# GpSimd's requests for expert rows, written out, with each group's indices copied one group ahead

## The chip, the cores and the metric

The kernel runs on one core of a Trainium2 chip. The metric is device time in microseconds for one execution of the whole program; the median of the runs shown stands for a kernel. TensorE is called PE, VectorE DVE, ScalarE ACT, GpSimd POOL and SyncE SP.

## The reference, cut to what matters

A two-layer decoder trunk over 256 tokens of 1024 features. Each layer mixes the tokens (a convolution, an RWKV and a sparse-attention group of heads, then a shared output product) and then passes them through an expert mixer, which the change is about:

```python
def chunk(hc):                                   # 128 tokens
    ...
    v1, i1 = lax.top_k(s1, 16); v2, i2 = lax.top_k(s2, 16)      # 8 heads
    sc, ci = lax.top_k(cand, 16)                 # cand: sums of all 16 x 16 pairs
    e = take(i1, ci // 16) * 128 + take(i2, ci % 16)            # expert numbers
    gw = jax.nn.softmax(sc, axis=-1)
    hid = jnp.einsum('chkd,cd->chk', u[e], hc)   # one row of u for each token and choice
    act = jax.nn.gelu(hid, approximate=False) * gw
    return jnp.einsum('chk,chkd->cd', act, v[e]) # one row of v for each token and choice
```

Each token chooses 8 x 16 = 128 of 16,384 experts. For each choice a row of `peer_u` and a row of `peer_v`, 1024 float32 or 4 KB each, is fetched from memory.

## The kernel before, in words

Tokens lie on the 128 partitions, in two tiles of 128 (t = 0 and 1). The 128 choices of a tile are taken in groups of eight (`GROUP`), so a layer has 32 groups (`NG`), 16 a tile. One *request* is one indirect DMA of POOL (line 507): it reads one column of indices from `idx_cur` and fetches 128 rows of 4 KB, one for each token. A group g has eight requests for u and eight for v.

Rows land in two rings of eight slots (`u_ring`, `v_ring`), slot k for the k-th request of a group. POOL asks for the u rows of group g alternating with the v rows of group g-1: u(g,0), v(g-1,0), u(g,1), v(g-1,1), and so on. Ahead of each request POOL waits until that slot has been used (`u_used`, `v_used`) with `gate` (line 310), which is a wait followed by an increment of a semaphore of its own.

DVE takes a dot product of each landed u row with the token (line 1223), writes it to `hid` and counts `u_used`. After eight of them ACT applies the gelu (line 779), DVE multiplies by the weights (line 1232), and ACT turns each weight into a diagonal matrix (line 785). PE multiplies that by the landed v row, adding in PSUM (line 1716), and counts `v_used`.

The indices of all groups stand in `idx_all`. DVE writes them as it chooses (`choose`, lines 1170 to 1206), two groups at a time, in between the dots of the first tile: `choose(0, h + 1)`, dots of group 2h, `choose(1, h)`, dots of group 2h + 1. `choice_ready` counts the groups whose indices stand. PE computes key scores for those choices in between too. In the second tile (groups 16 to 31) nothing is left to choose, and DVE, PE and ACT run loops over the groups.

`fetch_indices` (line 510) copies eight columns into one of three places (`NIDX`) in `idx_cur`, counts `idx_ready`, and waits for that count. It does so at the head of a group, in front of the group's first request. Groups 0 and 1 are written out; groups 2 to 31 are a `Fori` loop of ten rounds of three groups, in which waits and the copy's address are computed in registers. In the loop the copy also waits until all v rows of the group that last used its place have been used (line 532). Eight v requests for group 31 end the stage; PE finishes, DVE adds the result to x, and all engines meet at a barrier before the next layer.

Of the kernel before, what the change touches and what calls it, by code (L numbers as in the profile page):

```python
# [22 lines left out]
GROUP = 8  # L23
RING = GROUP
NIDX = 3
# [59 lines left out]
def build_trunk(nc, a, out):  # L85
# [9 lines left out]
    NG = T * TG  # L95

    u_rows = a["peer_u"].rearrange("l e d -> (l e) d")
    v_rows = a["peer_v"].rearrange("l e d -> (l e) d")

    with ExitStack() as ctx:  # L100
# [47 lines left out]
        idx_all = sb("idx_all", NG * GROUP, I32)  # L148
        idx_cur = sb("idx_cur", NIDX * GROUP, I32)
# [30 lines left out]
        u_ring = cut(scratch, 0, RING, D)  # L180
        v_ring = cut(scratch, RING * D, RING, D)
# [51 lines left out]
        u_landed = [sem(f"u_landed{i}") for i in range(RING)]  # L233
        v_landed = [sem(f"v_landed{i}") for i in range(RING)]
# [75 lines left out]
        def gate(eng, name, s, value):  # L310

            eng.wait_ge(s, value)
            eng.sem_inc(turns[name], 1)
# [50 lines left out]
        for l in range(DEPTH):  # L364
            with nc.Block() as block:
# [91 lines left out]
                @block.gpsimd  # L457
                def _(pool):
                    for v in (prw[:, :, 0:1], upad[:, :, 0:TAPS - 1], hidv, pc, zk[:, 2, :], zv[:, 2, :], ST):
                        pool.memset(v, 0.0).then_inc(zeros_set, 1)  # L460
                    s = Steps(pool, pool_steps)

                    def select(view, op, fill, base, pattern, cm):
                        s.then(pool.affine_select(out=view, in_=view, compare_op=op, fill=fill, base=base,
                                                  pattern=pattern, channel_multiplier=cm))


                    for t_, v in ((heads1, 1.0), (restart, 1.0), (causal_b, 0.0), (cmask_b, 0.0), (strict, 1.0),
                                  (incl, 1.0), (levels, 0.0), (heads_mean, 1.0 / HD), (any_cmp, 1.0)):
                        s.did(pool.memset(t_[:, :], v))  # L470
                    lv = levels[:, :].rearrange("p (l t) -> p l t", l=6)
                    halves = []
                    for i in range(6):
                        b = 1 << i
                        halves.append(lv[:, i, :].rearrange("p (n h b) -> p n h b", h=2, b=b)[:, :, 1, :])
                    s.wait()
                    s.did(pool.memset(restart[:, :].rearrange("p (c t) -> p c t", t=HD)[:, :, 0:1], 0.0))
                    for h_ in halves:
                        s.did(pool.memset(h_, 1.0))
                    s.then(pool.iota(iota_j[:, :], pattern=[[1, TOPK]], base=0, channel_multiplier=0,  # L480
                                     allow_small_or_imprecise_dtypes=True))

                    select(causal_b[:, :], ALU.is_ge, NEG, 0, [[-1, P]], 1)
                    cm3 = cmask_b[:, :].rearrange("p (t n) -> p t n", t=T)
                    select(cm3, ALU.is_ge, NEG, -(CMP_BLOCK - 1), [[P, T], [-CMP_STRIDE, 16]], 1)

                    s.then(pool.memset(cm3[:, :, N_C:16], NEG))
                    select(any_cmp[:, :], ALU.is_ge, 0.0, -(CMP_BLOCK - 1), [[P, T]], 1)
                    for m, base in ((strict, -1), (incl, 0)):
                        v = m[:, :].rearrange("p (c t) -> p c t", c=2)  # L490
                        select(v, ALU.is_ge, 0.0, base, [[HD, 2], [1, HD]], -1)
                        select(v, ALU.is_ge, 0.0, 0, [[-HD, 2], [0, HD]], 1)
                    for m in (heads1, heads_mean):
                        v = m[:, :].rearrange("p (c t) -> p c t", c=2)
                        select(v, ALU.is_ge, 0.0, 0, [[-HD, 2], [0, HD]], 1)
                        select(v, ALU.is_ge, 0.0, HD - 1, [[HD, 2], [0, HD]], -1)
                    for i, h_ in enumerate(halves):
                        b = 1 << i
                        n = P // (2 * b)
                        select(h_, ALU.is_ge, 0.0, 0, [[-2 * b, n], [0, b]], 1)  # L500
                        select(h_, ALU.is_ge, 0.0, b - 1, [[2 * b, n], [0, b]], -1)
                    pool.sem_inc(masks_set, 1)
                    def gather(table, ring, landed, used, b, k, n):

                        gate(pool, "pool", used, n + 1)
                        at = idx_cur[:, b * GROUP + k:b * GROUP + k + 1]
                        pool.indirect_dma_start(ring[:, k, :], None, table,  # L507
                                                bass.IndirectOffsetOnAxis(ap=at, axis=0)).then_inc(landed[k], 16)

                    def fetch_indices(b, g):  # L510

                        gate(pool, "pool", choice_ready, g + 1)
                        pool.tensor_copy(idx_cur[:, b * GROUP:(b + 1) * GROUP],  # L513
                                         idx_all[:, bass.ds(g * GROUP, GROUP)]).then_inc(idx_ready, 1)
                        gate(pool, "pool", idx_ready, g + 1)

                    for g in range(2):
                        fetch_indices(g, g)
                        for k in range(GROUP):
                            if g == 0 and k == 4:  # L520

                                pool.wait_ge(streamed, B_PEER + 2)
                                pool.sem_inc(turns["pool"], 1)
                            gather(u_rows, u_ring, u_landed, u_used, g, k, g * GROUP + k)
                            if g:
                                gather(v_rows, v_ring, v_landed, v_used, 0, k, k)
                    with pool.Fori(0, (NG - 2) // NIDX) as i:
                        for m in range(NIDX):
                            g = NIDX * i + (2 + m)
                            b = (2 + m) % NIDX  # L530

                            gate(pool, "pool", v_used, GROUP * (g - NIDX + 1) + RING)
                            fetch_indices(b, g)
                            for k in range(GROUP):
                                gather(u_rows, u_ring, u_landed, u_used, b, k, GROUP * g + k)
                                gather(v_rows, v_ring, v_landed, v_used, (b + NIDX - 1) % NIDX, k,
                                       GROUP * (g - 1) + k)
                    for k in range(GROUP):
                        gather(v_rows, v_ring, v_landed, v_used, (NG - 1) % NIDX, k, GROUP * (NG - 1) + k)


                @block.scalar
# [1302 lines left out]
```

## Time and profile before

| | us |
|---|---|
| runs shown, median of 3 | 2230.96 (2222.03 to 2239.04) |
| profiled execution, its own time | 2232.37 |
| its span in the trace | 2230.6 |
| PE busy | 1727.7 (77%) |
| DVE busy | 1325.4 (59%) |
| POOL busy | 1171.4 (53%), 1196 instructions |
| ACT busy | 445.0 (20%) |
| POOL's requests, u and v, 512 each | 548.2 and 576.5 |
| DMA, software queue (POOL's requests) | 536.94 MB, 65.1% of 16 engines' span |

An engine's busy time is a sum over the whole span, and stages differ. The trace's idle time stands in square brackets behind an instruction, with what ended it: another instruction's signal, a DMA's landing, or "issue", when nothing that the profile shows was waited for. DMA share is the mean busy share of 16 DMA engines. Times in timelines and windows count from the span's start. The first layer's expert stage runs from about 346 us, its first copy, to about 1111, the second layer's from about 1463 to about 2220. What is called the first half below is the first tile's part, what is called the second half the second tile's.

### The profile page before, as it was taken

Reading aid. Unit: us, or ns where it says so; the run is one execution under the profiler, and the core shown is the slowest. Engines: PE = TensorE matmul, PEld = TensorE weight load, DVE = VectorE, ACT = ScalarE, POOL = GpSimd, SP = SyncE. Lnnn points to the kernel's source line nnn. Section 1 sums busy time; section 2 is a strip of 40 time slices with the busy share of each in tenths; the row PEclk is TensorE's granted clock in tenths of the full one; section 3 lists DMA queues with packets and bytes.
Section 4 is the critical chain, followed back from the end, with each engine's and each line's share of the span. In section 5 each row is a group of like instructions: output and inputs, shape, how many; then the busy total and the mean of one; then the engine's idle time right before and its main releaser. Section 6 shows DMA issues by size and latency. Waiting matters only on the chain. (4 is left out here: it accounts for less than half of the span.)

```text
span 2230.6 us, 20941 instructions
## 1 busy us (share of the span) xinstructions
PE 1727.7 (77%) x5841; PEld 917.8 (41%) x5841; DVE 1325.4 (59%) x3030; ACT 445.0 (20%) x1028; POOL 1171.4 (53%) x1196
## 2 busy tenths in 40 slices
PE   5999986788776677667779999868887666776776
PEld 3887654344322222222248876534433222222222
DVE  4945558788885444444359555577788754444443
ACT  1132231212122111111111332211222211111111
POOL 2000005777777777777520000067777777777774
PEclk9978998999999999999979799989999999999999
DMA  8650237999999999999887402479999999999997
GB/s 307 241 197 1 76 109 265 336 364 355 346 365 345 348 390 371 352 360 367 299 318 252 156 1 79 151 266 358 351 349 361 361 349 355 365 367 364 366 364 272
DMA packets 210027, 646.66 MB, mean 290 GB/s; under 512 B 19012, under 2 KB 30624, under 8 KB 209952
## 3 DMA queue, kind: packets, MB, share of 16 engines
q0 software_dynamic: 147456, 536.94, 65.1%
q1 hardware_dynamic: 62496, 108.78, 13.9%
q8 instruction: 40, 0.66, 0.1%
q14 instruction: 35, 0.29, 0.0%
HBM read 644.59 MB, written 1.05 MB: 289 GB/s over the span
## 5 line engine op out<-in xcount | busy, mean ns | idle before, releaser
L1716 PE MATMUL bank<-scratch,nsa 128*128 128x512 f32 x2048 | 1017.4, 627 | 409.9 <-DMA scratch<-in_peer_v_dram,idx_cur 349.9
L1223 DVE CUSTOM_DVE_ANT_0 scratch<-scratch,tok 128x1024 f32<-128x1024 f32 x512 | 616.4, 1224 | 501.1 <-DMA scratch<-in_peer_u_dram,idx_cur 497.3
L1716 PEld LDWEIGHTS bank<-scratch,nsa 128*128 128x128 f32 x2048 | 364.6, 195 | 1053.5 <-issue 506.6
L507 POOL DMA_INDIRECT scratch<-in_peer_v_dram,idx_cur x512 | 576.5, 1126 | 156.1 <-issue 135.1
L507 POOL DMA_INDIRECT scratch<-in_peer_u_dram,idx_cur x512 | 548.2, 1071 | 208.3 <-issue 116.0
L785 ACT ACTIVATE nsa<-ident,act_w 128x128 f32<-128x128 f32 x512 | 205.4, 401 | 1081.8 <-PE bank L1716 1054.5
L513 POOL COPY idx_cur<-idx_all 128x8 int32 (+1 forms) x64 | 20.3, 317 | 647.1 <-DVEq L1206 646.8
L1323 PE MATMUL bank<-hT,wring 128*128 128x256 f32 x640 | 144.1, 388 | 0.2 <-DMA wring<-in_w_in_dram 0.2
L1323 PEld LDWEIGHTS bank<-hT,wring 128*128 128x128 f32 x640 | 124.7, 195 | 18.9 <-issue 1.0
L1293 PE MATMUL bank<-wring,cT 128*128 128x512 f32 x72 | 40.5, 697 | 30.2 <-DMA wring<-in_ada_w_dram 30.2
L1665 PE MATMUL bank<-wring,mixT 128*128 128x512 f32 x128 | 56.3, 595 | 5.4 <-DVE mixT L1122 3.7
L1461 PE MATMUL bank<-scratch 128*128 128x128 f32 x448 | 57.3, 287 | 0.6 <-DVE scratch L1032 0.6
L1689 PE MATMUL bank<-hT,wring 128*128 128x256 f32 x256 | 56.6, 379 | 0.0
L1461 PEld LDWEIGHTS bank<-scratch 128*128 128x128 f32 x448 | 54.6, 201 | 2.4 <-issue 2.4
L1689 PEld LDWEIGHTS bank<-hT,wring 128*128 128x128 f32 x256 | 48.1, 191 | 6.2
L692 ACT ACTIVATE tok<-bank,stat 128x128 f32<-128x128 f32 (+1 forms) x64 | 26.4, 416 | 111.7 <-DVE stat L1082 111.7
L887 DVE SCALAR_TENSOR_TENSOR conv<-conv,cols_p 128x256 f32<-128x256 f32 x120 | 47.7, 478 | 0.0
L846 DVE SCALAR_TENSOR_TENSOR tok<-scratch,cT,tok 128x512 f32<-128x512 f32 x56 | 42.1, 752 | 2.0
L779 ACT ACTIVATE gel<-hid 128x8 f32<-128x8 f32 x64 | 13.4, 209 | 147.4 <-DVE hid L1223 147.3
L1223 DVE DVE_READ_ACCUMULATOR2_ANT hid<- 128x1 f32 x512 | 42.0, 82 | 0.0
L1570 PE MATMUL bank<-nsa 64*128 64x256 f32 (+1 forms) x128 | 39.9, 393 | 0.0
L1082 DVE TENSOR_REDUCE stat<-bank 128x2 f32<-128x256 f32 (+1 forms) x32 | 17.8, 557 | 36.7 <-PE bank L1572 36.4
(314 smaller groups left out, 1574.6 us busy)
## 6 DMA issues: line engine op xcount, KB each, us to landing
wring<-in_ada_w_dram SPq DMA_DIRECT2D x24, 1024.0 KB, 7.4
scratch<-in_ada_w_dram SPq DMA_DIRECT2D x24, 1024.0 KB, 10.6
wring<-in_w_in_dram SPq DMA_DIRECT2D x20, 1024.0 KB, 7.3
wring<-in_w_out_dram SPq DMA_DIRECT2D x8, 1024.0 KB, 6.2
wring<-in_peer_wq_dram SPq DMA_DIRECT2D x8, 1024.0 KB, 6.3
scratch<-in_peer_u_dram,idx_cur POOLq DMA_INDIRECT x512, 6.2
scratch<-in_peer_v_dram,idx_cur POOLq DMA_INDIRECT x512, 6.2
scratch<-in_peer_wq_dram SPq DMA_DIRECT2D x4, 1024.0 KB, 7.1
```

The source lines that it names most:

```text
L507: pool.indirect_dma_start(ring[:, k, :], None, table, bass.IndirectOffsetOnAxis(ap=at, axis=0)).then_inc(landed[k], 16)
L785: act.activation(diag[k % 2], ident[:, :], ACT.Copy, scale=act_w[:, b * GROUP + k:b * GROUP + k + 1])\
L846: ins = stt(out=total, in0=weights(i, k), scalar=cT[:, k:k + 1], in1=total, op0=ALU.mult, op1=ALU.add)
L887: ins = stt(out=cval[:, i, :], in0=win, scalar=col(row), in1=cval[:, i, :], op0=ALU.mult, op1=ALU.add)
L1223: dve.tensor_tensor_reduce(out=row, in0=row, in1=tok3[:, t, :], scale=1.0, scalar=0.0, op0=ALU.mult, op1=ALU.add, accum_out=hid[:, b * GRO ...
L1293: ins = mm(to[:, :], cT[:, k:k + 1].to_broadcast([P, P]), weights(i, k), start=(k == 0), stop=False)
L1323: ins = mm(bank[n % 4][:, i * SEQ:(i + 1) * SEQ], weights(ch, k)[:, cols], hT3[:, k, :], start=(k == 0), stop=(k == KC - 1))
L1461: ins = mm(bank[b + j][:, (u % 4) * P:(u % 4 + 1) * P], lhs[:, u, :], rhs[:, u, :] if rhs is not None else ident[:, :], start=True, stop=True)
L1570: mm(bank[k % 2][:, b * n:(b + 1) * n], qT[rows, h // 2, t * P:(t + 1) * P], keys[rows, h // 4, 0:n], start=True, stop=False, skip_group_c ...
L1665: ins = mm(bank[n - B_OUT][:, :], mix3[:, k, t * P:(t + 1) * P], weights(CH_OUT + i, k), start=(k == 4), stop=(k == 3))
L1689: ins = mm(bank[2 + h % 2][:, j * SEQ + t0:j * SEQ + t1], weights(CH_PEER + h // 2, k)[:, c0:c0 + P], hT3[:, k, t0:t1], start=(k == 0), st ...
L1716: ins = mm(bank[2 * t + c][:, :], diag[k % 2], v_ring[:, k, c * 512:(c + 1) * 512], start=False, stop=False, skip_group_check=True)
```

## The change

The loop over groups 2 to 31 is gone; all requests of all 32 groups are written out with constant waits and addresses. `gate` is no longer used on POOL: each request has a plain wait. `copy_indices(g + 1)` stands behind the last u request of group g and in front of the last v request of that group, and waits for the choice and, from g = 3 on, for the uses of v rows as before. The wait for the copied indices stands at the head of the group that uses them. The order of the requests, the rings, the places in `idx_cur` and all other engines are the same.

```diff
--- before.py
+++ after.py
@@ -500,43 +500,38 @@
                         select(h_, ALU.is_ge, 0.0, 0, [[-2 * b, n], [0, b]], 1)
                         select(h_, ALU.is_ge, 0.0, b - 1, [[2 * b, n], [0, b]], -1)
                     pool.sem_inc(masks_set, 1)
-                    def gather(table, ring, landed, used, b, k, n):
-
-                        gate(pool, "pool", used, n + 1)
-                        at = idx_cur[:, b * GROUP + k:b * GROUP + k + 1]
+                    def gather(table, ring, landed, used, g, k):
+
+                        pool.wait_ge(used, GROUP * g + k + 1)
+                        at = (g % NIDX) * GROUP + k
                         pool.indirect_dma_start(ring[:, k, :], None, table,
-                                                bass.IndirectOffsetOnAxis(ap=at, axis=0)).then_inc(landed[k], 16)
-
-                    def fetch_indices(b, g):
-
-                        gate(pool, "pool", choice_ready, g + 1)
-                        pool.tensor_copy(idx_cur[:, b * GROUP:(b + 1) * GROUP],
-                                         idx_all[:, bass.ds(g * GROUP, GROUP)]).then_inc(idx_ready, 1)
-                        gate(pool, "pool", idx_ready, g + 1)
-
-                    for g in range(2):
-                        fetch_indices(g, g)
+                                                bass.IndirectOffsetOnAxis(ap=idx_cur[:, at:at + 1], axis=0))\
+                            .then_inc(landed[k], 16)
+
+                    def copy_indices(g):
+
+                        pool.wait_ge(choice_ready, g + 1)
+                        if g >= NIDX:
+                            pool.wait_ge(v_used, GROUP * (g - NIDX + 1) + RING)
+                        at = (g % NIDX) * GROUP
+                        pool.tensor_copy(idx_cur[:, at:at + GROUP], idx_all[:, g * GROUP:(g + 1) * GROUP])\
+                            .then_inc(idx_ready, 1)
+
+                    copy_indices(0)
+                    for g in range(NG):
+                        pool.wait_ge(idx_ready, g + 1)
                         for k in range(GROUP):
                             if g == 0 and k == 4:
 
                                 pool.wait_ge(streamed, B_PEER + 2)
-                                pool.sem_inc(turns["pool"], 1)
-                            gather(u_rows, u_ring, u_landed, u_used, g, k, g * GROUP + k)
+                            gather(u_rows, u_ring, u_landed, u_used, g, k)
+
+                            if k == GROUP - 1 and g < NG - 1:
+                                copy_indices(g + 1)
                             if g:
-                                gather(v_rows, v_ring, v_landed, v_used, 0, k, k)
-                    with pool.Fori(0, (NG - 2) // NIDX) as i:
-                        for m in range(NIDX):
-                            g = NIDX * i + (2 + m)
-                            b = (2 + m) % NIDX
-
-                            gate(pool, "pool", v_used, GROUP * (g - NIDX + 1) + RING)
-                            fetch_indices(b, g)
-                            for k in range(GROUP):
-                                gather(u_rows, u_ring, u_landed, u_used, b, k, GROUP * g + k)
-                                gather(v_rows, v_ring, v_landed, v_used, (b + NIDX - 1) % NIDX, k,
-                                       GROUP * (g - 1) + k)
+                                gather(v_rows, v_ring, v_landed, v_used, g - 1, k)
                     for k in range(GROUP):
-                        gather(v_rows, v_ring, v_landed, v_used, (NG - 1) % NIDX, k, GROUP * (NG - 1) + k)
+                        gather(v_rows, v_ring, v_landed, v_used, NG - 1, k)
 
 
                 @block.scalar
```

## Rows read from the trace of the kernel before

**Rows 1.** The page's 40 slices: busy tenths of POOL.

```profile
POOL 2000005777777777777520000067777777777774
```

**Rows 2.** Waits of POOL, 387 to 1098 us: total, times, longest.

```profile
POOL scratch L507 <- issue: 119.2, 391, 0.3
POOL scratch L507 <- POOL idx_cur L513: 25.3, 26, 1.0
POOL scratch L507 <- PE bank L1716: 24.0, 70, 1.0
```

**Rows 3.** The index copy's line in 380:735 and 735:1100: count, durations, first and last start.

```profile
L513 POOL COPY idx_cur<-idx_all x15: 194/205/800, 388.1 to 722.2; 128x8 int32 x15
...
L513 POOL COPY idx_cur<-idx_all x15: 194/199/551, 744.7 to 1066.9; 128x8 int32 x15
```

**Rows 4.** Timeline of POOL at a boundary: start, length, operation, idle before.

```profile
743.80 0.94 POOL L507 DMA_INDIRECT scratch<-in_peer_v_dram,idx_cur  x1 [0.31 <-issue]
744.74 0.40 POOL L513 COPY idx_cur<-idx_all 128x8 int32 x1
746.11 0.96 POOL L507 DMA_INDIRECT scratch<-in_peer_u_dram,idx_cur  x1 [0.97 <-POOL idx_cur L513]
```

**Rows 5.** Groups by line on POOL, 387:735, then 735:1098: busy, mean ns.

```profile
L507 POOL DMA_INDIRECT scratch<-in_peer_v_dram,idx_cur x117 | 134.0, 1146 | 35.7 <-issue 34.1 <-PE bank L1716 1.5
L507 POOL DMA_INDIRECT scratch<-in_peer_u_dram,idx_cur x116 | 127.9, 1103 | 45.4 <-issue 26.2 <-POOL idx_cur L513 10.7 <-PE bank L1716 8.5
L513 POOL COPY idx_cur<-idx_all 128x8 int32 x15 | 4.8, 322 | 0.0
...
L507 POOL DMA_INDIRECT scratch<-in_peer_v_dram,idx_cur x130 | 140.6, 1081 | 39.6 <-issue 31.7 <-PE bank L1716 7.9
L507 POOL DMA_INDIRECT scratch<-in_peer_u_dram,idx_cur x124 | 131.2, 1058 | 47.8 <-issue 27.1 <-POOL idx_cur L513 14.6 <-PE bank L1716 6.1
```

**Rows 6.** Timeline of DVE and POOL in the second half.

```profile
939.35 1.23 DVE L1223 CUSTOM_DVE_ANT_0 scratch<-scratch,tok 128x1024 f32<-128x1024 f32 x1 [2.20 <-DMA scratch<-in_peer_u_dram,idx_cur]
939.50 1.88 POOL L507 DMA_INDIRECT scratch<-in_peer_u_dram,idx_cur  x1 [0.31 <-PE bank L1716]
...
949.10 0.94 POOL L507 DMA_INDIRECT scratch<-in_peer_u_dram,idx_cur  x1 [0.30 <-issue]
```

**Rows 7.** Timeline of DVE and POOL in the first half.

```profile
501.95 1.23 DVE L1223 CUSTOM_DVE_ANT_0 scratch<-scratch,tok 128x1024 f32<-128x1024 f32 x1 [0.19 <-DVE idx_all L1204]
...
506.59 1.99 POOL L507 DMA_INDIRECT scratch<-in_peer_v_dram,idx_cur  x1 [0.30 <-issue]
...
509.93 0.96 POOL L507 DMA_INDIRECT scratch<-in_peer_u_dram,idx_cur  x1 [0.97 <-PE bank L1716]
```

**Rows 8.** Windows: engines' busy times, PE clock, DMA share, GB/s.

```profile
387.00:735.00 348.00, 267.93 (x675) 120.30 (x674) 259.98 (x729) 74.47 (x160) 266.80 (x248) 0.97 0.95 350
735.00:1098.00 363.00, 251.79 (x512) 87.44 (x511) 160.41 (x271) 54.34 (x143) 275.72 (x269) 0.99 0.98 366
...
948.00:958.00 10.00, 6.42 (x15) 2.22 (x13) 3.87 (x7) 1.41 (x4) 7.48 (x8) 1.00 0.96 343
...
854.00:864.00 10.00, 7.57 (x17) 2.63 (x16) 5.10 (x9) 1.44 (x5) 7.42 (x8) 1.00 1.03 411
```

**Rows 9.** Timeline of POOL at the stage's start.

```profile
348.73 0.94 POOL L507 DMA_INDIRECT scratch<-in_peer_u_dram,idx_cur  x1 [0.30 <-issue]
...
362.96 1.16 POOL L507 DMA_INDIRECT scratch<-in_peer_u_dram,idx_cur  x1 [5.60 <-DVE hid L1223]
```

**Rows 10.** The page's DMA queues: packets, MB, share.

```profile
q8 instruction: 40, 0.66, 0.1%
```

**Rows 11.** The page's DMA issues: count, us to landing.

```profile
scratch<-in_peer_u_dram,idx_cur POOLq DMA_INDIRECT x512, 6.2
```

**Rows 12.** Timeline of POOL, two copies in a row.

```profile
951.32 0.20 POOL L513 COPY idx_cur<-idx_all 128x8 int32 x1
...
976.44 0.20 POOL L513 COPY idx_cur<-idx_all 128x8 int32 x1
```

## The prediction

> **What bounds the kernel now.** I read the profile from the coarse to the fine. The 40 slices first: each layer ends in a long stretch in which POOL stands at 7 of 10 without a break [rows 1]. That is the expert stage, and the DMA engines are nearly always busy in it too (below), so either they or GpSimd's requests set its pace. Then the waits of POOL in the first such stretch: of 487 pauses none is longer than 1.0 us, and nearly all are the same 0.3 us with no releaser ("issue") or with a PE release that had come just before [rows 2]. POOL never stands waiting for a free ring slot. It is itself the queue that never rests: 16 requests, a copy of indices, 16 requests again. The line of the copy gives the length of a group: 15 copies from 388.1 to 722.2 us are 14 groups of 23.86 us, and 15 from 744.7 to 1066.9 are 14 of 23.01 [rows 3]. The second layer does the same once more.
>
> The boundary between two groups shows what the change aims at: a request ends at 744.74, the copy takes 0.40 and POOL is then idle for 0.97 us before the next request, where any other request follows the last after 0.30 or 0.31 [rows 4]. The rest adds up. In the first half of the stretch a request takes 1.124 us on average (261.9 us over 233), in the second 1.070 (271.8 over 254) [rows 5]. With 0.30 behind each, 16 of them are 22.8 and 21.9 us; with 0.32 for the copy [rows 5] and the extra 0.67 the groups come to 23.8 and 22.9, against 23.86 and 23.01 measured. POOL's own chain fills the group without a gap.
>
> Why is the mean above 0.94? A request that starts while VectorE's dot product runs is held until it ends: one that started at 939.50, 0.15 after the dot's start, took 1.88 us, while one at 949.10 with no dot running took 0.94 [rows 6]. In the first half eight dots come in a row after VectorE's choosing, and requests then take 1.99 [rows 7]. So the lengthening belongs to the eight dots of a group, whose number the change leaves alone.
>
> Is DMA the real bound? Its share is 0.95 and 0.98 in the two halves, at 350 and 366 GB/s [rows 8]. A share near 1 would say full, but it is no measure of speed: in ten microseconds at share 1.03 the same engines moved 411 GB/s, in ten others at 0.96 only 343 [rows 8]. A group is 16 requests of 128 rows of 4 KB, 8.39 MB; at 411 GB/s that is 20.4 us, at 366 22.9. There is room, though not much. The Trainium skill, page "SBUF — State Buffer", section "Summary: rules for kernel authors", says to reckon about 358 GB/s for HBM to SBUF; by that estimate a group can't take less than 23.4 us and the change would bring nothing. The 411 GB/s window of this trace, with one core running, speaks against it as a ceiling.
>
> **The change, part by part.** (1) The copy moves from the front of group g+1 to behind the last u request of group g. It costs its 0.32 us as before. The stall behind it goes: the last v request is already queued and stands between copy and next group. That request takes at least 0.94 us after a 0.30 us pause, 1.24 us together, and the sequencer needs 0.97 us from the end of the copy to the start of the first request that depends on it, so that is covered with 0.27 us to spare. What remains behind the copy is the ordinary pause before a request. No row shows a request that follows a copy without waiting for it. Its bounds are 0 (the copy itself starts with no pause) and 0.97 [rows 4]; I take 0.30, the pause before every request that waits for nothing. Saved: 0.97 - 0.30 = 0.67 us a boundary. Boundaries that count are those of groups 2 to 31, 30 a layer; the copy for group 1 lies in front of a 5.60 us wait for VectorE's first dots and hides there before and after [rows 9]. 60 x 0.67 = 40.2 us.
>
> (2) The writing out. The loop's register arithmetic and the semaphore increment after each wait run on POOL's sequencer, and the first groups, which are written out already, have the same 0.30 pause as the loop's [rows 4, 9]. So the pause isn't theirs, and I take 0. From below: if the pause did shrink it would be at most 0.30 a request; I don't count it, since it stands in written-out requests too. From above: the code grows by some 480 requests a layer, which must be fetched. The whole program now fetches 0.66 MB by one queue in 40 packets and 0.1% of the DMA time [rows 10]; as bandwidth that is nothing. The Trainium skill, page "Runtime: NRT & Kernel Launch", section "Instruction fetch mechanics", says that sequential fetching is mostly hidden and a taken branch is what stalls; by it this term is 0 or a small gain.
>
> (3) New waits. The copy waits for every use of v group g-2, the same value for which the v request right behind it waits, so nothing queues behind it that didn't before. It also waits for the choice of group g+1, one request earlier than now. VectorE chooses a head ahead, before the dots of group g-1, and the last u request of group g needs a slot that those dots freed; only at group 16 does the choice come behind the dots of group 14. The copy there didn't wait before (no pause above 1.0 us [rows 2]) and now comes one request, 1.4 us, earlier: 0, within 2 us.
>
> (4) What is late next. With POOL faster, slots are wanted sooner. A u row lands 6.2 us after its issue [rows 11] and its dot takes 1.2, against a turn of 22.3 us. In the first half choosing holds the dots back: the first dot of one group began at 501.95 and its slot was wanted again at 509.93, 6.8 us after it ended [rows 7]. 0.67 us a group doesn't use that up, since VectorE isn't full there (260 of 348 us busy [rows 8]) and catches up in each group. Behind the stream nothing changes: the last requests, PE's last products and the barrier follow as before, so what POOL saves leaves the span.
>
> **Sum.** 2232.4 us for the profiled execution, 40.2 less is 2192.2. That execution is 1.4 us above the median of the runs shown, 2230.96, so I say 2191. Groups would be 23.2 and 22.3 us, at 361 and 376 GB/s, inside what the windows showed.
>
> **Rivals.**
> (a) DMA absorbs it. If the engines, 0.95 to 0.98 busy [rows 8], can't hold 376 GB/s on average, landings fall behind, dots come later and strike more requests, and POOL loses in longer requests what it gained. With half absorbed or more: saving 0 to 20 us, about 2222. For it: the share. Against: the 411 GB/s window, and POOL never shows a wait for DMA. The same time results if the sequencer doesn't run ahead and the 0.97 us only moves. The rule of 358 GB/s in the Trainium skill, cited above, names this case. Chance 0.16.
> (b) A deeper gain. The pause drains the queue of transfers in each group, after which landings come unevenly. Without it the second half could come three quarters of the way from its mean 366 to 411 GB/s [rows 8], 400, which is 21.0 us a group: 2.0 us less in 30 groups is 60, with 20 from the first half 80, so about 2151. For it: groups already differ; against: the dots hold requests whatever DMA does. Chance 0.14.
> (c) Slower: the beat with VectorE. In the second half a dot starts when a u row lands, and its place against the requests decides whether it holds one. One group went from 951.32 to 976.44, 25.1 us [rows 12]. The boundary pause shifts that beat once a group. If without it the stream stayed in the bad beat, 30 groups would take 2.1 us more than 23.0: +63 against -40 gives 2254. It decides once over 19 of the 30 groups change to it. A group of 25.1 is rare now and the copy still shifts the beat; chance 0.07. Exposed fetches of code would end on the same side; chance 0.03.
>
> **Chances and range.** Forecast (18 to 60 us saved, 2171 to 2213) 0.60, (b) 0.14, (a) 0.16, (c) and fetches 0.10. The lower end reaches into (b), and with the copy's pause at 0 (60 x 0.97 = 58 us) is at 2173; I put it at 2158. The upper end takes in the light cases of (a): 2217. Changes below 1%, 22 us, can't be told from none: the runs before alone spread from 2222 to 2239. Faster by over 1% means below 2209: nearly all of the forecast and (b), 0.73; within 1% 0.19; slower 0.08.
>
> **What would show it.** After each copy a POOL pause of 0.30 in place of 0.97, and none of 0.97 at the next u request; copies 23.2 us apart in the first half and 22.3 in the second; requests still 1.12 and 1.07 us on average; DMA at 361 and 376 GB/s. If the requests' mean rises by 0.04 (0.67/16) the gain is absorbed (a); if it falls, (b). New POOL waits for PE, VectorE or the choice longer than 1 us would make (3) or (4) wrong, and pauses of several us with no releaser would be fetches.

## The result, and the profile after

The changed kernel takes 2145.57 us (median of 4, 2136.03 to 2151.64) against 2226.49 (median of 4, 2220.34 to 2239.04) of the kernel before. The ratio is 0.9626, 95% interval 0.9565 to 0.9687: 3.7% faster, about 81 us. I had forecast 2191 us, 40 us less, and a range down to 2158. The way was right, the size half of what came. The profiled execution took 2149.9 us, its span is 2148.2; before it was 2232.37, so 82.5 us are to be explained. Medians here are of all executions of a kernel; ratios and their intervals leave out those more than 1.5% above its fastest.

The page of the changed kernel: 40 slices of POOL (busy tenths) and of GB/s, then the copies (busy us, mean ns of one, idle before).

```profile
POOL 2000003778778777777620000048778778777774
...
GB/s 301 245 227 1 69 52 231 350 373 350 364 374 352 371 367 365 402 410 410 401 262 264 227 1 79 81 251 361 362 374 355 355 372 357 406 409 410 410 410 280
...
L517 POOL COPY idx_cur<-idx_all 128x8 int32<-128x8 int32 x64 | 24.1, 377 | 642.7 <-DVEq L1201 642.5
```

POOL's slices in the expert stage now show 8s among the 7s that stood in [rows 1]: the same requests in less time. The copy takes 377 ns on average over all 64; before, the 15 of the first half took 322 [rows 5]. Single copies now take up to 1.27 us (below).

The copy's own line, in four windows: first layer's first and second half, then the second layer's.

```profile
L517 POOL COPY idx_cur<-idx_all x15: 194/368/711, 388.6 to 714.6; 128x8 int32<-128x8 int32 x15
...
L517 POOL COPY idx_cur<-idx_all x15: 194/205/1161, 736.9 to 1036.9; 128x8 int32<-128x8 int32 x15
...
L517 POOL COPY idx_cur<-idx_all x15: 205/387/1267, 1453.6 to 1778.2; 128x8 int32<-128x8 int32 x15
...
L517 POOL COPY idx_cur<-idx_all x15: 194/199/525, 1801.3 to 2091.5; 128x8 int32<-128x8 int32 x15
```

A line gives the count, the shortest, median and longest time in ns, and the first and last start; 15 copies are 14 groups. First halves: 326.0/14 = 23.29 and 23.19 us a group, against 23.86 before [rows 3]; the forecast was 23.2. Second halves: 300.0/14 = 21.43 and 290.2/14 = 20.73 us, against 23.01 [rows 3]; the forecast was 22.3. Most of the missing 40 us lies there.

POOL's requests by line, 387 to 711 us, then 711 to 1056.

```profile
L507 POOL DMA_INDIRECT scratch<-in_peer_v_dram,idx_cur x112 | 131.0, 1170 | 32.1 <-issue 26.5 <-PE bank L1711 5.6
L507 POOL DMA_INDIRECT scratch<-in_peer_u_dram,idx_cur x112 | 124.5, 1111 | 34.2 <-issue 34.2
...
L507 POOL DMA_INDIRECT scratch<-in_peer_u_dram,idx_cur x129 | 132.6, 1028 | 39.3 <-issue 35.7 <-PE bank L1711 3.7
L507 POOL DMA_INDIRECT scratch<-in_peer_v_dram,idx_cur x129 | 131.0, 1015 | 37.1 <-issue 30.7 <-PE bank L1711 6.4
```

In the first half a request takes 1.14 us on average, about as before (1.124 [rows 5]). In the second it takes 1.02, against 1.070. The forecast had held it fixed.

Windows: busy times of PE, PE's loads, DVE, ACT and POOL, PE's clock, DMA share, GB/s.

```profile
387.00:711.00 324.00, 253.80 (x652) 116.80 (x652) 253.27 (x715) 69.18 (x151) 257.95 (x238) 0.98 0.97 361
...
880.00:1040.00 160.00, 122.32 (x251) 42.38 (x250) 77.81 (x133) 26.77 (x70) 122.96 (x134) 1.00 1.03 410
1840.00:2100.00 260.00, 198.63 (x408) 68.67 (x406) 127.06 (x216) 43.28 (x114) 199.91 (x216) 1.00 1.03 410
```

From 880 us on, and in the second layer from 1840 on, the engines move 410 GB/s for 160 and 260 us without a break. Before, a window of ten microseconds did [rows 8]. The share is 1.03 against 0.98 [rows 8]: here it says little about speed.

What such a stretch looks like, on the timeline of POOL and DVE (start, length, operation, idle before):

```profile
973.20 0.94 POOL L507 DMA_INDIRECT scratch<-in_peer_v_dram,idx_cur  x1 [0.30 <-issue]
973.42 1.23 DVE L1218 CUSTOM_DVE_ANT_0 scratch<-scratch,tok 128x1024 f32<-128x1024 f32 x1 [1.33 <-DMA scratch<-in_peer_u_dram,idx_cur]
...
974.44 1.01 POOL L507 DMA_INDIRECT scratch<-in_peer_u_dram,idx_cur  x1 [0.30 <-issue]
...
975.46 0.19 POOL L517 COPY idx_cur<-idx_all 128x8 int32<-128x8 int32 x1
...
975.82 0.96 POOL L507 DMA_INDIRECT scratch<-in_peer_v_dram,idx_cur  x1 [0.16 <-issue]
975.98 1.22 DVE L1218 CUSTOM_DVE_ANT_0 scratch<-scratch,tok 128x1024 f32<-128x1024 f32 x1 [1.33 <-DMA scratch<-in_peer_u_dram,idx_cur]
...
977.09 0.94 POOL L507 DMA_INDIRECT scratch<-in_peer_u_dram,idx_cur  x1 [0.30 <-issue]
```

A v request starts, and 0.22 us later a u row has landed and its dot product begins, when the request is already under way and isn't held. The dot ends at 974.65, 0.21 us after the next u request has started, which is held for 0.07 us (1.01 against 0.94). Then the same again 2.56 us later. Two requests in 2.56 us is 1.28 us each, the 410 GB/s of the windows, and a group is 16 x 1.28 = 20.5 us. I read this as DMA setting the pace; POOL's own chain is hardly shorter here, and what tells them apart is the changed kernel with its dots from PSUM, below. The copy slips in front of a v request and shifts it by 0.06 us; the dot still begins behind the request's start. I call this the clean beat.

### The profile page after: what moved, and what is told of

It is laid out like the page before. It is cut to its first block and busy times, and to the rows that moved or that the text cites. A ratio compares the mean times of both kernels' runs of the same rounds, so it can differ in the third digit from the quotient of the medians.

```text
span 2148.2 us, 19029 instructions
## 1 busy us (share of the span) xinstructions
PE 1708.1 (80%) x5841; PEld 910.4 (42%) x5841; DVE 1325.4 (62%) x3030; ACT 444.3 (21%) x1028; POOL 1139.6 (53%) x1196
## 5 line engine op out<-in xcount | busy, mean ns | idle before, releaser
L1711 PE MATMUL bank<-scratch,nsa 128*128 128x512 f32 x2048 | 1000.7, 619 | 348.6 <-DMA scratch<-in_peer_v_dram,idx_cur 294.9
L507 POOL DMA_INDIRECT scratch<-in_peer_v_dram,idx_cur x512 | 545.6, 1066 | 147.5 <-issue 126.8
L517 POOL COPY idx_cur<-idx_all 128x8 int32<-128x8 int32 x64 | 24.1, 377 | 642.7 <-DVEq L1201 642.5
L1318 PEld LDWEIGHTS bank<-hT,wring 128*128 128x128 f32 x640 | 122.5, 192 | 20.5 <-DMA wring<-in_w_in_dram 2.9
L1288 PE MATMUL bank<-wring,cT 128*128 128x512 f32 x72 | 41.9, 719 | 30.9 <-DMA wring<-in_ada_w_dram 30.9
```

The lines of the kernel that those rows point to most:

```text
L507: pool.indirect_dma_start(ring[:, k, :], None, table, bass.IndirectOffsetOnAxis(ap=idx_cur[:, at:at + 1], axis=0))\
L1288: ins = mm(to[:, :], cT[:, k:k + 1].to_broadcast([P, P]), weights(i, k), start=(k == 0), stop=False)
L1318: ins = mm(bank[n % 4][:, i * SEQ:(i + 1) * SEQ], weights(ch, k)[:, cols], hT3[:, k, :], start=(k == 0), stop=(k == KC - 1))
L1711: ins = mm(bank[2 * t + c][:, :], diag[k % 2], v_ring[:, k, c * 512:(c + 1) * 512], start=False, stop=False, skip_group_check=True)
```

## The experiments

Two theories after the result. **Theory 1:** the pause at the boundary cost its own length and, beyond that, broke the clean beat once a group, after which dot products held requests until the beat was found again or the next pause came. **Theory 2** was a different rival each time: the written-out form, the transfers, or the mere length of a pause.

**The copy moved, the loop kept.** In the kernel before, the copy for group g+1 and its waits go in front of the last v request; only the wait for the copied indices stays at the head. The last three groups are written out, so that no copy follows the last.

```diff
+                    def group(g, b, first=False, last=False):
                         gate(pool, "pool", idx_ready, g + 1)
                         for k in range(GROUP):
...
+                            if k == GROUP - 1 and not last:
+                                fetch_indices((b + 1) % NIDX, g + 1)
```

> The loop over groups stays, with its registers and the increment behind each wait; only the copy of indices moves in front of the last v request of the group before. Theory 1 (the 0.97 us pause is the cause, twice: by itself, and because it breaks a steady beat of requests, landings and dot products, in which DMA sets the pace at 20.5 us a group): as the changed kernel, 2140 to 2155 us, second half reaching 20.5 us a group. Theory 2 (the written-out form matters, POOL's sequencer gets further ahead without register arithmetic): the greater part of the 80 us is missing, 2185 to 2226.

Measured: 2138.13 us, ratio 0.9594 (0.9518 to 0.967). The move alone gives all of the gain; writing out adds nothing to it. One of its four executions, the profiled one, took 2192.76 us, though the others took 2131.73 to 2140.39, and its granted clock, 0.954, is that of one of them. Its page's GB/s, and the copy's line in 735 to 1100 us:

```profile
GB/s 305 235 218 1 77 87 267 358 356 379 340 362 363 365 365 378 359 343 358 360 260 277 223 1 69 61 247 362 363 377 365 338 407 347 356 359 410 410 410 287
...
L515 POOL COPY idx_cur<-idx_all x14: 200/716/1248, 755.7 to 1059.4; 128x8 int32 x12, 128x8 int32<-128x8 int32 x2
```

In the first layer no slice reaches 410 GB/s: a group of the second half takes 303.7/13 = 23.4 us, no less than in the kernel before, and the median copy takes 0.72 us, since most copies there start while a dot runs. In the second layer 410 comes near the end. So the early copy makes the clean beat possible and doesn't force it: this execution missed it for a whole layer. Why it did isn't shown, and that it took about what I had forecast is chance: almost all of its gain came in the second layer.

**Written out, the copy at the head.**

```diff
-                    copy_indices(0)
                     for g in range(NG):
+                        copy_indices(g)
                         pool.wait_ge(idx_ready, g + 1)
...
-                            if k == GROUP - 1 and g < NG - 1:
-                                copy_indices(g + 1)
```

> All requests written out as in the changed kernel, but the copy stands at the head of its own group and is waited for at once, as before. Theory 1: as the kernel before, 2220 to 2235 us, pause of 0.97 us behind each copy, groups of 23.9 and 23.0 us. Theory 2: 2145 to 2190.

Measured: 2179.18 us, ratio 0.9789 (0.972 to 0.9857). The time lies in the range of Theory 2, and Theory 1 had the pause wrong. The timeline of POOL at a boundary, behind the last v request:

```profile
953.59 0.20 POOL L517 COPY idx_cur<-idx_all 128x8 int32<-128x8 int32 x1
954.07 0.96 POOL L507 DMA_INDIRECT scratch<-in_peer_u_dram,idx_cur  x1 [0.27 <-POOL idx_cur L517]
```

The request needs the copy and still follows it in 0.27 us, not 0.97 [rows 4]. So the pause isn't the time that a dependent request takes, as I had written. Something else that the written-out form dropped made it. In the second half, 735 to 1100 us:

```profile
L517 POOL COPY idx_cur<-idx_all x14: 194/199/558, 752.9 to 1041.9; 128x8 int32<-128x8 int32 x14
```

289.0/13 = 22.2 us a group: the pause is gone, the clean beat is not there.

**The same, with the increments back.** Each wait on POOL is again followed by an increment of a semaphore.

```diff
-                        pool.wait_ge(used, GROUP * g + k + 1)
+                        gate(pool, "pool", used, GROUP * g + k + 1)
...
-                        pool.wait_ge(idx_ready, g + 1)
+                        gate(pool, "pool", idx_ready, g + 1)
```

> Written out, copy at the head of its own group and waited for at once, and again an increment of a semaphore behind each of POOL's waits. The earlier kernel without these increments paused only 0.27 us behind each copy. Theory 1 (the increments, issued one by one between wait and request, make the pause 0.97 us; the loop's registers do not): 0.9 to 1.06 us behind each copy and 2220 to 2235 us, as the kernel before. Theory 2 (the loop's register arithmetic makes the pause): pause of 0.27 to 0.4 us and 2170 to 2190 us.

Measured: 2230.63 us (10 runs), ratio 0.9987 (0.9936 to 1.0039). The timeline at a boundary:

```profile
771.71 0.20 POOL L517 COPY idx_cur<-idx_all 128x8 int32<-128x8 int32 x1
772.81 0.96 POOL L507 DMA_INDIRECT scratch<-in_peer_u_dram,idx_cur  x1 [0.90 <-POOL idx_cur L517]
```

0.90 us, and the whole time of the kernel before, without any loop. The increments behind the waits made the pause; the loop's registers did not, except perhaps for the last 0.07 us. Taking them away is worth 51 us (2230.6 to 2179.2) as long as a wait for the copy stands at the head of the group. Where the copy is early, no gain from it can be seen, as the kept loop showed.

**The copy one request earlier, in front of a u request.**

```diff
+                            if k == GROUP - 1 and g < NG - 1:
+                                copy_indices(g + 1)
                             gather(u_rows, u_ring, u_landed, u_used, g, k)
-                            if k == GROUP - 1 and g < NG - 1:
-                                copy_indices(g + 1)
```

> The changed kernel with the copy one request earlier, in front of the last u request of the group instead of behind it; nothing waits for it sooner. Theory 1 (the beat: a copy in front of a u request shifts the requests into the running dot product, a copy in front of a v request doesn't): like the written-out kernel with the copy at the head, 2165 to 2185 us, second half at 22 to 22.5 us a group. Theory 2 (what counts is only how long POOL pauses behind the copy, and that is 0.16 us in either place): as the changed kernel, 2136 to 2152 us.

Measured: 2186.02 us, ratio 0.9771 (0.9683 to 0.986). One request's difference in place costs 40 us. POOL and DVE at such a copy, then the copy's line in the second half:

```profile
937.12 1.23 DVE L1218 CUSTOM_DVE_ANT_0 scratch<-scratch,tok 128x1024 f32<-128x1024 f32 x1 [1.32 <-DMA scratch<-in_peer_u_dram,idx_cur]
937.85 0.55 POOL L517 COPY idx_cur<-idx_all 128x8 int32<-128x8 int32 x1
...
938.56 0.97 POOL L507 DMA_INDIRECT scratch<-in_peer_u_dram,idx_cur  x1 [0.16 <-DVE hid L1218]
...
939.69 1.22 DVE L1218 CUSTOM_DVE_ANT_0 scratch<-scratch,tok 128x1024 f32<-128x1024 f32 x1 [1.33 <-DMA scratch<-in_peer_u_dram,idx_cur]
939.83 1.90 POOL L507 DMA_INDIRECT scratch<-in_peer_v_dram,idx_cur  x1 [0.30 <-issue]
```

```profile
L517 POOL COPY idx_cur<-idx_all x15: 196/207/561, 735.8 to 1048.0; 128x8 int32<-128x8 int32 x15
```

Here the copy falls into the dot (937.12 to 938.35), is itself held (0.55 against 0.19 us) and the u request starts after the dot's end. One request later the v request comes 0.14 us behind the start of the next dot and is held until that ends, 1.90 us. A group takes 312.2/14 = 22.3 us. The pause behind the copy is 0.16 us, as in the changed kernel, so its length is not what differs.

**A few heads only.** Groups 26 and 29 copy at their head and wait at once, all others as in the changed kernel.

```diff
+PAUSED = (26, 29)
...
+                        if g in PAUSED:
+                            copy_indices(g)
                         pool.wait_ge(idx_ready, g + 1)
```

> The changed kernel, but groups 26 and 29 of each layer copy their indices at their head and wait at once, 0.27 us; all others as in the changed kernel. Theory 1 (the copy in front of a u request throws the requests out of the steady beat, and finding back takes a while): groups of 20.5 us up to 25, then 21.5 to 25 us for one to several groups after 26 and 29. Theory 2 (only the time of the pause counts): groups 26 and 29 take 20.5 to 20.8 us and the others stay at 20.5.

Measured: 2169.68 us, one run. The copies for groups 24 to 28 of the first layer:

```profile
876.31 0.19 POOL L518 COPY idx_cur<-idx_all 128x8 int32<-128x8 int32 x1
...
896.79 0.20 POOL L518 COPY idx_cur<-idx_all 128x8 int32<-128x8 int32 x1
...
918.50 0.53 POOL L518 COPY idx_cur<-idx_all 128x8 int32<-128x8 int32 x1
...
940.16 0.57 POOL L518 COPY idx_cur<-idx_all 128x8 int32<-128x8 int32 x1
...
961.96 0.20 POOL L518 COPY idx_cur<-idx_all 128x8 int32<-128x8 int32 x1
```

24 to 25 is 20.5 us. The copy of 26 stands a request further back, so 21.7 is 20.5 and one request. From it to the next are only 15 requests, 19.2 us at the clean pace, and it took 21.7; the one after took 21.8. One copy in front of a u request, with a pause of 0.27 us, and the clean beat is gone for two groups; from 961.96 the next 17 requests, up to the copy of group 29 at 983.70, took 21.7 us, again 1.28 each.

**One more copy and wait in mid-group.**

```diff
+                            if k == 3 and g:
+                                pool.tensor_copy(restart[:, 0:GROUP], iota_j[:, 0:GROUP])...
+                                pool.wait_ge(turns["pool"], g)
```

> The changed kernel with one more small copy behind the fourth u request of each group, and a wait for it, so that the 0.97 us pause is back in the middle of the group instead of at its head. Theory 1, with the pause harmful wherever it stands: all of the gain is lost and the second copy's 0.2 to 0.3 us a group comes on top, 2225 to 2250 us, second half at 23 us a group. Rival: it is the place at the head of the group, after a run of landings, that hurts; then only the pause's own 0.67 + 0.25 us a group is paid, about 55 us: 2195 to 2205.

Measured: 2197.13 us, ratio 0.9793 (0.9677 to 0.9909), runs from 2168.48 to 2232.98. The added copy, near the end of the first layer:

```profile
1047.15 0.20 POOL L532 COPY restart<-iota_j 128x8 f32<-128x8 f32 x1
1047.63 0.96 POOL L507 DMA_INDIRECT scratch<-in_peer_v_dram,idx_cur  x1 [0.27 <-POOL restart L532]
```

The experiment missed its aim, since the pause was 0.27 us and not 0.97. Its trace has clean groups of 20.5 us at the end of both layers, so in front of a v request even this one lets the clean beat stand once it is reached. It was reached late, from group 26 of the first layer and group 20 of the second; that the runs spread because each reached it at another time would fit, but only this one was traced. This doesn't decide between the theories.

**Dot products with one input in SBUF.** In the second half the tokens are read from a copy in PSUM. (The copy takes two instructions of VectorE a layer.) First in the kernel before:

```diff
+        tok_psum = ctx.enter_context(nc.psum_tensor("bank4", [P, 1024], F32))
...
+                            of = tok_psum[:, :] if t else tok3[:, t, :]
+                            dve.tensor_tensor_reduce(out=row, in0=row, in1=of, scale=1.0, scalar=0.0,
```

> The kernel before with the same dot products from PSUM in the second half. Theory 1: the 0.97 us pause stays but breaks nothing; second half at 16 x 0.94 + 15 x 0.30 + 0.20 + 0.97 = 20.7 to 20.9 us a group in place of 23.0, some 67 us less in 32 groups: about 2165 us. Theory 2 (the pause drains the transfers' queue, and that slows them whatever the dots do): second half stays above 22 us, 2215 to 2235 us.

Measured: 2156.33 us, ratio 0.9656 (0.9593 to 0.9719). DVE and POOL in the second half, then the copy's line:

```profile
959.62 1.22 DVE L1227 CUSTOM_DVE_ANT_0 scratch<-scratch,bank 128x1024 f32<-128x1024 f32 x1 [1.90 <-DMA scratch<-in_peer_u_dram,idx_cur]
959.82 0.94 POOL L510 DMA_INDIRECT scratch<-in_peer_v_dram,idx_cur  x1 [0.30 <-issue]
...
968.23 0.20 POOL L516 COPY idx_cur<-idx_all 128x8 int32 x1
...
969.40 0.96 POOL L510 DMA_INDIRECT scratch<-in_peer_u_dram,idx_cur  x1 [0.97 <-DVE hid L1227]
```

```profile
L516 POOL COPY idx_cur<-idx_all x15: 196/201/208, 738.8 to 1030.7; 128x8 int32 x15
```

A request that starts 0.20 us into a dot takes 0.94 us; in [rows 6] one at 0.15 us took 1.88. The dot itself still takes 1.22. The pause of 0.97 is there, and a group takes 291.9/14 = 20.85 us: 16 requests, their pauses, the copy and the 0.97. Without holds the old pause costs 0.3 us a group, and the old kernel gains 73 us. The Trainium skill, page "SBUF — State Buffer", section "Who interferes with whom", says that a VectorE instruction with at most one input in SBUF, outside its two-port modes, doesn't contend with GpSimd; these rows agree.

The changed kernel with the same dots:

> The changed kernel; in the second half of each stage the dot product reads the tokens from a copy in PSUM, so it has one input in SBUF instead of two. Theory 1 (requests are held only by dot products with both inputs in SBUF, and that hold is what made groups of 22 to 23 us out of 20.5): no request of the second half above 1.1 us, all its groups at 20.5 us from the first on, 15 to 20 us less than the changed kernel, 2120 to 2132 us. Theory 2 (the transfers themselves stumble, and dots have nothing to do with it): second half unchanged, 2136 to 2152 us.

Measured: 2139.45 us (2125.48 to 2140.26), ratio 0.9561 (0.9493 to 0.963); 6 us less than the changed kernel, which the spread of the two doesn't separate, where I had expected 15 to 20. The copy's line and the time from issue to landing, in the second half:

```profile
L520 POOL COPY idx_cur<-idx_all x15: 196/200/207, 730.2 to 1011.3; 128x8 int32<-128x8 int32 x15
```

```profile
scratch<-in_peer_u_dram,idx_cur POOLq DMA_INDIRECT x53, 11.7
```

POOL now does a group in 281.1/14 = 20.1 us, ahead of DMA's 20.5, and the transfers queue: 11.7 us to landing in place of 6.2 [rows 11]. The last v requests of the first layer then wait for slots and come 2.56 us apart for the lack of landed rows, though POOL alone could issue every 1.24: two transfers of 1.28 each, so DMA does set the pace of the clean beat. Part of what was missing is this: from the copy of group 31 to the last request POOL takes 36.0 us (1011.3 to 1047.3) against 30.9 (1036.9 to 1067.8) in the changed kernel. Another 10.6 us went between the two expert stages, where the two kernels are the same (from the last request of the first to the first copy of the second 356.5 us against 345.9); why isn't shown. And the changed kernel had already found the clean beat in a good half of its second halves.

**Short dot products.** The changed kernel with dots over 128 columns; the rest of each sum is left out.

```diff
-                            row = u_ring[:, k, :]
+                            row = u_ring[:, k, 0:P]
```

> The changed kernel with dot products over 128 of the 1024 columns (the rest of each sum is left out), so that VectorE is in them about a quarter of the time; transfers, copies and requests are the same. Theory 1 (holds by dot products are all that keeps a group above 20.5 us, in the first half too): every group from the second on at 20.2 to 20.8 us, some 28 x 2.6 = 73 us less in the first half and 20 in the second: about 2050 us. Rival (transfers alone can't keep 20.5 in the first half): first half above 22 us a group, 2115 to 2125.

> The kernel before with dot products over 128 of the 1024 columns (the rest of each sum is left out). Theory 1: its pause of 0.97 us costs its own length and no more, groups of 20.7 to 21.1 us in both halves, about 2075 us, so that the change is worth only 15 to 30 us where dots are short, against 82 with the full ones. Theory 2 (the pause slows the transfers behind it, dots or not): groups stay above 22 us and the difference between the two kernels with short dots is again 60 us or more.

Measured: 2054.0 us for the changed kernel, ratio 0.9215 (0.9134 to 0.9295), and 2070.98 us for the kernel before, 0.9296 (0.9217 to 0.9376). The copy's line over the first layer's stage, changed kernel:

```profile
L517 POOL COPY idx_cur<-idx_all x29: 194/201/547, 399.2 to 973.7; 128x8 int32<-128x8 int32 x29
```

And in the kernel before, with a boundary on its timeline:

```profile
L513 POOL COPY idx_cur<-idx_all x30: 194/199/297, 381.1 to 987.8; 128x8 int32 x30
```

```profile
612.83 0.21 POOL L513 COPY idx_cur<-idx_all 128x8 int32 x1
614.00 0.96 POOL L507 DMA_INDIRECT scratch<-in_peer_u_dram,idx_cur  x1 [0.97 <-POOL idx_cur L513]
```

574.5/28 = 20.5 and 606.7/29 = 20.9 us a group, in both halves. The same pause of 0.97 us is worth 17 us in all once dots are short, against 81 us with full ones. And the first half, at 23.2 us with full dots, also runs at 20.5: its 2.7 us a group go with the full dots, whose holds make up 16 x 0.20 = 3.2 us there (a mean request of 1.14 us less 0.94).

**No copy at all.** Requests read their indices from the tile of all indices.

```diff
-                                                bass.IndirectOffsetOnAxis(ap=idx_cur[:, at:at + 1], axis=0))
+                                                bass.IndirectOffsetOnAxis(ap=idx_all[:, at:at + 1], axis=0))
```

> Written out, and the requests read their indices straight from the tile of all indices; no copy and no wait for one. If POOL sets the pace in the first half, 28 groups lose the copy's 0.35 to 0.5 us: 10 to 14 us less than the changed kernel, 2132 to 2138 us. If DMA sets the pace in the second half once the beat is steady, groups there stay at 20.5 us and gain nothing. If instead DMA sets it everywhere now, there is no change at all: 2145.

Measured: 2135.88 us, ratio 0.9589 (0.9511 to 0.9666). First half of the first layer, end of the second:

```profile
380.00:700.00 320.00, 259.51 (x658) 117.76 (x656) 254.00 (x715) 69.75 (x152) 251.38 (x226) 0.96 0.97 369
1830.00:2100.00 270.00, 205.68 (x419) 71.32 (x417) 130.84 (x222) 44.55 (x117) 205.97 (x210) 0.99 1.02 407
```

The time isn't clear of the changed kernel's. It moves 369 GB/s against 361 in the first half, and 407 in the second, no faster than with the copy. With the dots from PSUM as well:

> No copy of indices at all, and dot products from PSUM in the second half. Theory 1: second half at DMA's own 20.5 us a group from its first group on, first half as in the kernel without copies: 2112 to 2125 us, the fastest of all.

Measured: 2132.76 us (2128.23 to 2135.17), ratio 0.9549 (0.9487 to 0.9611), the lowest median of the kernels that do all the work, though not clear of the two before it, and above the 2112 to 2125 that I expected.

```profile
380.00:700.00 320.00, 251.30 (x648) 116.52 (x647) 246.53 (x693) 68.98 (x150) 252.60 (x218) 0.98 0.96 358
1830.00:2100.00 270.00, 206.53 (x424) 71.51 (x422) 131.52 (x224) 44.87 (x118) 198.84 (x212) 1.00 1.03 410
```

410 GB/s at the end is the clean pace; what is left is the first half, 358 GB/s here, where the dots still read the tokens from SBUF.

## Why the prediction was wrong

**What bounds the kernel: right.** POOL's chain set the pace, DMA had room, the length above 0.94 us came from dot products. Short dots took a group to 20.9 us with nothing else changed.

**(1) The moved copy: its own saving about right, and the reason of the pause wrong.** I took 0.30 us as what stays behind the copy; it is 0.16 where a request follows that doesn't wait, so the pause itself saves 0.81 us a boundary and not 0.67. But I read the 0.97 us as what a dependent request needs. A dependent request needs 0.27; the rest was the increments. The forecast of 0 for (2), the written-out form, holds only together with the move. It would have been 51 us off for the written-out form alone.

**(3) and (4), new waits and what is late next: right.** No POOL wait above 0.3 us appears from 387 to 1058 us, and none is for the choice; those that a PE release ended are the ordinary 0.3 us:

```profile
POOL scratch L507 <- issue: 127.3, 431, 0.3
POOL scratch L507 <- PE bank L1711: 15.7, 52, 0.3
```

No pause of several microseconds points to fetches of code.

**The sum: one term was missing, and it is the miss.** "Requests still 1.12 and 1.07 us on average" was the assumption, and its reason was that the lengthening "belongs to the eight dots of a group, whose number the change leaves alone". That step failed: how many dots there are didn't change, but how long they hold requests did. Between 760 and 1040 us 33 of 197 requests took over 1.3 us in the trace before, and 11 of 211 in the one after. The first half kept it, and came out as forecast (a request took 1.14 us, a group 23.29 and 23.19 against 23.2). In the second half of the first layer the mean fell to 1.02, and the group to 20.5 us once the clean beat stood. I counted the boundary pause by its own length, though the holds depend on where requests stand against dots, and a copy with its pause in front of a u request shifted just that once a group. With full dots the pause, counted by removing it with its place, is worth 81 us; with short ones 17.

**The rivals.** (b), a deeper gain near 2151 us, is what happened, and I gave it 0.14. That its number fits is partly luck: I put it down to the drained queue of transfers, and the dots from PSUM show that the pause hardly slows a group when dots hold nothing (20.85 us), so the drained queue by itself isn't it. (c) had the right mechanism, the beat, and for the median the wrong sign: I asked whether removing the pause could leave the stream in the bad beat, and not whether bad beats were the pause's work. The 2192.76 us of the kept loop are such a case for one layer. The evidence for both signs was in the trace: a group of 25.1 us [rows 12], and 411 GB/s for ten microseconds within others [rows 8]. (a) is refuted by 410 GB/s over 260 us. The Trainium skill's page "SBUF — State Buffer", section "Summary: rules for kernel authors", says to reckon about 358 GB/s for HBM to SBUF; the trace moved more, with one core running, and the measurement decides. The lower end of the range, 2158, cut through (b) where it should have held it.

**What stays open.** When the clean beat is reached: group 23 in the first layer of the changed kernel's trace, group 20 in the second, later with one more copy, and in one execution of the kept loop not at all in the first layer. What decides it was not tested, and each kernel has one trace. And why landings come unevenly outside it (2.20 us of idle time before the dot in [rows 6], 1.33 before those of the clean beat) was not tested by itself; in the clean stretches it doesn't happen.

## What to carry to other kernels

Where one stream holds another for part of the time, as dot products with two SBUF inputs here hold requests and copies, the two can have a beat. A small stall or a small instruction in the wrong place can then cost more than its length, because it shifts the beat, so price it twice: by its length, and by the difference between the best and the mean stretch of the trace. Surer than tuning the beat is to take the hold away: one input of the dot product in PSUM gained 73 us in the kernel before, with its pause left in, and its four executions lie within 8 us. And an increment behind a wait cost nothing ahead of an ordinary request (0.30 us with it and without), but 0.63 us behind a copy that is waited for.

## What the runs showed of the hardware that I had not expected

- A request that needs a copy just made follows it in 0.27 us; with an increment of a semaphore behind each wait it is 0.90 us.
- A copy of eight columns takes 0.19 us, and 0.55 when it starts 0.73 us into a dot product (937.85): it is held as the requests are. The dots themselves stay at 1.22 to 1.23 us beside them.
- DMA moves 410 GB/s for 260 us, with requests of 128 rows of 4 KB at 1.28 us each, at share 1.03; at share 0.98 it moved 366. The share says little about the speed.
- A dot product of 128 x 1024 with one input in PSUM takes 1.22 us, as with both in SBUF.
